# Nine up-projection slabs of a gated feed-forward as 2x2 block products: seven products of sums for eight

## The diff under test

Slabs 2 to 10 of each layer no longer compute `W^T h` tile by tile. A slab's weights are four blocks: gate half and value half, each split in two by the contraction (features 0 to 3 and 4 to 7 of `hT`, four tiles each). The activations are four blocks: the same two feature halves by two token halves. The result is four blocks too, gate and value by the two token halves. Eight block products become seven (`one` to `seven`), each of eight matmuls with 128 columns, on sums of blocks:

- Four sums of token blocks (`tsum`) are made once a layer by GpSimd.
- Four sums of weight blocks (`wsum`, 128x1024 each) are made for each slab, two by GpSimd and two by VectorE, into three rotating sets in the part of the ring that the experts used before.
- Products accumulate in three banks a slab (A, B, D). ScalarE copies A after `one`, D after `five` and A after `six` into SBUF (`held`); VectorE adds these copies to a bank in three small adds; the last block is copied by ScalarE. All four blocks land in `upc` in SBUF, from which VectorE now runs the convolution.
- On TensorE, the last three products of slab j-1 stand between those of slab j. The last slab's are put between parts of the first down slab, whose matmuls keep their number and shape.
- A ring slot is refilled once product `four` and all four weight sums of its slab are done. VectorE's loop now runs the convolution two slabs behind.

The core of the diff:

```diff
+        tsum = A3.view[:, 17920:17920 + 2048].rearrange("p (n k c) -> p n k c", n=4, k=4)
+        held = A3.view[:, 14336:14336 + 1536].rearrange("p (n b i c) -> p n b i c", n=3, b=2, i=2)
+        upc = cat.rearrange("p k t -> p (k t)").rearrange("p (b j t) -> p b j t", b=2, j=4)
+        wsum = ringflat[:, 3 * SLAB:].rearrange("p (b n q) -> p b n q", b=3, n=4)
+        FIRST_SUMMED = 2
+        LAST_UP = FFT // 2 - 1
+        order = [(n, FIRST_SUMMED) for n in ("one", "two", "five", "six")]
+        for j in range(FIRST_SUMMED + 1, LAST_UP + 1):
+            order += [("one", j), ("two", j), ("seven", j - 1), ("five", j), ("six", j), ("four", j - 1), ("three", j - 1)]
+        order += [(n, LAST_UP) for n in ("seven", "four", "three")]
+        product_at = {step: n + 1 for n, step in enumerate(order)}
...
-                for j in range(2, FFT // 2):
-                    w2 = up_slab(j)
-                    for v in range(2):
-                        tiles(ph3, ("up", j, v), [(half(i), lambda k, i=i: w2[:, v, k, i * P:(i + 1) * P], h)
-                                                  for i in range(2)], KT)
-                for j in range(FFT // 2):
+                for j in range(FIRST_SUMMED):
                     last_unit3[where3[("up", j)]] = ("up", j, 1)
+
+                def raw(j, v, k):
+                    return up_slab(j)[:, v, 4 * k:4 * k + 4, :]
+
+                def summed(j, n):
+                    m = j - FIRST_SUMMED
+                    pe.wait_ge(S("weights_summed" if n < 3 else "weights_summed_late"),
+                               due("weights_summed", 2 * m + (n + 1) % 2 + 1))
+                    return wsum[:, m % 3, n - 1, :].rearrange("p (k c) -> p k c", k=4)
+
+                def product(b, w4, b4, first=False, end=False):
+
+                    for i in range(2):
+                        for k in range(4):
+                            last = mm(PS[:, b, th(i)], w4[:, k, th(i)], b4[:, k, :], start=(first and i == 0 and k == 0),
+                                      stop=(end and i == 1 and k == 3), skip_group_check=True)
+                    last.then_inc(S("up_products"), 1)
+
+                def one_and_two(j):
+
+                    b = ph3.hold(pe, ("A", j))
+                    product(b, raw(j, 0, 0), hT[:, 0:4, th(0)], first=True)
+                    b = ph3.hold(pe, ("B", j))
+                    product(b, raw(j, 0, 1), hT[:, 4:8, th(0)], first=True, end=True)
+
+                def seven(j):
+
+                    pe.wait_ge(S("held_copied"), held_due(j, 3))
+                    product(ph3.place(("A", j)), summed(j, 3), tsum[:, 2])
+
+                def five_and_six(j):
+
+                    b = ph3.hold(pe, ("D", j))
+                    w4 = summed(j, 1)
+                    if j == FIRST_SUMMED:
+                        pe.wait_ge(S("tokens_summed"), due("tokens_summed", 4))
+                    product(b, w4, tsum[:, 0], first=True)
+                    w4 = summed(j, 2)
+                    pe.wait_ge(S("held_copied"), held_due(j, 1))
+                    product(ph3.place(("A", j)), w4, tsum[:, 1])
+
+                def four(j):
+
+                    pe.wait_ge(S("fourth_read"), due("fourth_read", j - FIRST_SUMMED + 1))
+                    product(ph3.place(("A", j)), raw(j, 1, 1), tsum[:, 3], end=True)
+
+                def three(j):
+
+                    pe.wait_ge(S("held_copied"), held_due(j, 2))
+                    product(ph3.place(("D", j)), summed(j, 4), hT[:, 4:8, th(1)], end=True)
+
+                for j in range(FIRST_SUMMED, FFT // 2):
+                    one_and_two(j)
+                    if j > FIRST_SUMMED:
+                        seven(j - 1)
+                    five_and_six(j)
+                    if j > FIRST_SUMMED:
+                        four(j - 1)
+                        three(j - 1)
...
+                def down_slab(j, fs):
+
+                    w = slab3("down", j // 4, 4, D)
+                    pe.wait_ge(S("gated"), due("gated", (j + 4) // 2))
+                    for f in fs:
+                        for k in range(4):
+                            last = mm(PS[:, banks[f // 2], half(f % 2)], w[:, k, f * P:(f + 1) * P], gated[:, j + k, :],
+                                      start=(f % 2 == 0 and j + k == 0), stop=False, skip_group_check=True)
+                    return last
+
+                down_slab(0, range(4))
+                seven(LAST_UP)
+                down_slab(0, range(4, 6))
+                four(LAST_UP)
+                three(LAST_UP)
                 if l + 1 == LAYERS:
                     b_xo = [ph3.bank(pe, ("xo", 0, g)) for g in range(2)]
                 banks.append(ph3.bank(pe, ("down", 3)))
-                for j in range(0, 16, 4):
-                    w = slab3("down", j // 4, 4, D)
-                    pe.wait_ge(S("gated"), due("gated", (j + 4) // 2))
-                    for f in range(KT):
-                        for k in range(4):
-                            last = mm(PS[:, banks[f // 2], half(f % 2)], w[:, k, f * P:(f + 1) * P], gated[:, j + k, :],
-                                      start=(f % 2 == 0 and j + k == 0), stop=False, skip_group_check=True)
-                    last.then_inc(S("down_read"), 1)
+                down_slab(0, range(6, KT)).then_inc(S("down_read"), 1)
+                for j in range(4, 16, 4):
+                    down_slab(j, range(KT)).then_inc(S("down_read"), 1)
...
+                        elif SL3[before][0] == "up":
+                            n = SL3[before][1] - FIRST_SUMMED + 1
+                            sp.wait_ge(S("up_products"), products_due("four", SL3[before][1]))
+                            sp.wait_ge(S("weights_summed"), due("weights_summed", 2 * n))
+                            sp.wait_ge(S("weights_summed_late"), due("weights_summed_late", 2 * n))
...
+                for j in range(FIRST_SUMMED, FFT // 2 + 2):
+                    if j - 2 >= FIRST_SUMMED:
+                        act.wait_ge(S("value_conv"), due("value_conv", j - 2 - FIRST_SUMMED + 1))
+                        gelu(j - 2)
+                    if j < FFT // 2:
+                        for n, (step, at) in enumerate((("one", "A"), ("five", "D"), ("six", "A"))):
+                            act.wait_ge(S("up_products"), products_due(step, j))
+                            A(held[:, n, j % 2], two(ph3.place((at, j))), ACT.Copy).then_inc(S("held_copied"), 1)
+                    if FIRST_SUMMED < j <= FFT // 2:
+                        act.wait_ge(S("up_products"), products_due("four", j - 1))
+                        b = ph3.place(("A", j - 1))
+                        A(upc[:, (j - 1) % 2, 2:4, th(0)], two(b), ACT.Copy).then_inc(psum_free[b], 1)
...
+                def up_conv(j, v, srcs):
+
+                    return conv([gcv[:, j % 2, 2 * v + i, :] for i in range(2)], srcs,
+                                [[ffn_tap(q_, FFT * v + 2 * j + i) for q_ in range(FFN_CONV)] for i in range(2)])[-1]
...
+                def sum_weights_late(j):
+
+                    m = j - FIRST_SUMMED
+                    i = where3[("up", j)]
+                    dve.wait_ge(ll[i % 3], total3[i % 3] * l + loads3[i])
+                    if m >= 3:
+                        dve.wait_ge(S("up_products"), products_due("three", j - 3))
+                    quarter = ring[:, i % 3, :].rearrange("p (v k q) -> p v k q", v=2, k=2)
+                    V.tensor_tensor(wsum[:, m % 3, 2, :], quarter[:, 0, 0, :], quarter[:, 1, 0, :], ALU.subtract)\
+                        .then_inc(S("weights_summed_late"), 1)
+                    dve.wait_ge(S("weights_summed"), due("weights_summed", 2 * m + 2))
+                    V.tensor_tensor(wsum[:, m % 3, 3, :], quarter[:, 0, 1, :], wsum[:, m % 3, 1, :], ALU.subtract)\
+                        .then_inc(S("weights_summed_late"), 1)
+
+                two = lambda b: PS[:, b, 0:T].rearrange("p (i c) -> p i c", i=2)
+                for j in range(FIRST_SUMMED, FFT // 2 + 2):
+                    m = j - 2
+                    if m >= FIRST_SUMMED:
+                        dve.wait_ge(S("held_copied"), held_due(m, 3))
+                        dve.wait_ge(S("up_products"), products_due("three", m))
+                        b = ph3.place(("D", m))
+                        V.tensor_tensor(upc[:, m % 2, 0:2, th(1)], held[:, 2, m % 2], two(b), ALU.add).then_inc(psum_free[b], 1)
+                        ph3.freed(dve, ("D", m))
+                        dve.wait_ge(S("gated"), due("gated", m - 1))
+                        up_conv(m, 0, [upc[:, m % 2, i, :] for i in range(2)]).then_inc(S("value_conv"), 1)
+                        ph3.freed(dve, ("A", m))
+                        dve.wait_ge(S("fourth_read"), due("fourth_read", m - FIRST_SUMMED + 1))
+                        link(up_conv(m, 1, [upc[:, m % 2, 2 + i, :] for i in range(2)]))
+                    if FIRST_SUMMED < j <= FFT // 2:
+                        dve.wait_ge(S("held_copied"), held_due(j - 1, 2))
```

(93 more changed lines are left out.)

## What the kernel has to compute

```python
def conv_geglu_ffn(h, w_up, conv_w, w_down):
    up = causal_depthwise_conv(h @ w_up, conv_w)      # w_up: 1024 x 5632, three taps over the tokens
    gate, val = jnp.split(up, 2, axis=-1)
    return (jax.nn.gelu(gate, approximate=True) * val) @ w_down
```

## The kernel as it stood

| | us |
|---|---|
| median of 3 runs | 1811.91 |
| lowest, highest | 1811.27, 1812.07 |
| profiled execution, its time | 1812.99 |
| profiled execution, its span | 1811.2 |
| TensorE busy in the span | 1743.7 (96%) |
| TensorE weight loads | 1322.5 (73%) |
| VectorE busy | 632.1 (35%) |
| ScalarE busy | 290.1 (16%) |
| GpSimd busy | 72.3 (4%) |

### Its profile

The page is one execution under the profiler, slowest core; times in us unless marked ns, Lnnn a source line. Parts: engine busy times, 40 slices in busy tenths (PEclk is TensorE's granted clock), DMA queues, the critical chain, the costliest instruction groups (busy, mean ns, idle before and its releaser), DMA issues.

```text
span 1811.2 us, 23200 instructions
## 1 busy us (share of the span) xinstructions
PE 1743.7 (96%) x10024; PEld 1322.5 (73%) x10024; DVE 632.1 (35%) x1304; ACT 290.1 (16%) x452; POOL 72.3 (4%) x86
## 2 busy tenths in 40 slices
PE   6999899989999999999999999999999999999997
PEld 2447788884544545454798889888899898998887
DVE  3007433141111111110287535444047844454403
ACT  2003302030000000000124322000012432100001
POOL 4000000000000000000102200000000210000000
PEclk8999999999999999999999999999999999999999
DMA  9772313556999999999443023544334302254440
GB/s 349 266 275 94 139 47 111 203 201 288 428 428 428 428 428 427 427 427 428 144 166 114 12 83 96 184 147 174 122 112 141 109 31 93 94 181 145 139 163 24
DMA packets 116704, 375.66 MB, mean 207 GB/s; under 512 B 12714, under 2 KB 62226, under 8 KB 101136
## 3 DMA queue, kind: packets, MB, share of 16 engines
q1 hardware_dynamic: 115236, 373.54, 53.8%
q0 software_dynamic: 1216, 0.89, 0.2%
q10 hardware_dynamic: 172, 0.05, 0.0%
HBM read 373.41 MB, written 1.05 MB: 207 GB/s over the span
## 4 chain that ended last, share of the span: by engine, by line
PE 75%; DMA 16%; DVE 7%; ACT 1%; issue 1%; SPq 0%; DVEq 0%
PE PS L552 39%; DMA ring<-in_moe_w_dram 14%; PE PS L865 8%; PE PS L1320 6%; PE PS L1287 3%; PE PS L1262 3%; PE PS L1329 2%; PE PS L896 2%; PE PS L773 2%; PE PS L977 1%; DMA ring<-in_w_in_dram 1%; DVE arena L2239 1%; PE PS L838 1%; PE PS L587 1%; PE PS L986 1%
## 5 line engine op out<-in xcount | busy, mean ns | idle before, releaser
L552 PE MATMUL PS<-arena,ring 128*128 128x256 f32 (+1 forms) x2496 | 561.7, 387 | 2.7 <-DMA ring<-in_w_in_dram 1.7
L552 PEld LDWEIGHTS PS<-arena,ring 128*128 128x128 f32 x2496 | 473.7, 191 | 84.9 <-issue 18.0
L865 PE MATMUL PS<-ring,arena 128*64 128x512 f32 x1024 | 225.1, 593 | 7.9 <-DMA ring<-in_moe_w_dram 6.7
L865 PEld LDWEIGHTS PS<-ring,arena 128*64 128x64 f32 x1024 | 74.2, 137 | 155.6 <-issue 155.5
L896 PE MATMUL PS<-ring,arena 128*64 128x512 f32 x512 | 113.4, 595 | 0.5 <-ACT arena L1631 0.5
L1320 PE MATMUL PS<-arena,ring 128*128 128x256 f32 x512 | 110.8, 379 | 0.0
L2239 DVE SCALAR_TENSOR_TENSOR arena<-PS,colsL,arena 128x255 f32<-128x255 f32 (+2 forms) x248 | 108.1, 477 | 4.4
L1320 PEld LDWEIGHTS PS<-arena,ring 128*128 128x128 f32 x512 | 97.3, 190 | 13.2
L2237 DVE TENSOR_SCALAR arena<-PS,colsL 128x256 f32<-128x256 f32 x112 | 49.0, 479 | 152.9 <-PE PS L552 138.7
L552 PE MATMUL PS<-arena 128*128 128x128 f32 (+3 forms) x704 | 87.4, 282 | 6.8 <-DVE arena L2450 3.3
L2157 DVE TENSOR_TENSOR arena<-arena,PS 128x512 f32<-128x512 f32 x16 | 16.9, 1053 | 215.0 <-PE PS L865 215.0
(11 more groups left out here) (377 smaller groups left out, 1618.2 us busy)
## 6 DMA issues: line engine op xcount, KB each, us to landing
ring<-in_moe_w_dram SPq DMA_DIRECT2D x96, 2048.0 KB, 16.5
ring<-in_w_in_dram SPq DMA_DIRECT2D x23, 2048.0 KB, 8.3
ring<-in_ffn_w_up_dram SPq DMA_DIRECT2D x44, 1024.0 KB, 7.1
ring<-in_w_mod_dram SPq DMA_DIRECT2D x24, 1024.0 KB, 9.8
ring<-in_ffn_w_down_dram SPq DMA_DIRECT2D x10, 2048.0 KB, 7.8
ring<-in_w_out_dram SPq DMA_DIRECT2D x4, 2048.0 KB, 7.8
ring<-in_w_gla_br_dram SPq DMA_DIRECT2D x2, 2048.0 KB, 8.5
ring<-in_w_o_dram SPq DMA_DIRECT2D x2, 2048.0 KB, 8.7
```

The costliest lines, as they stand in the source:

```text
L552: last = mm(PS[:, b, place] if not isinstance(place, tuple) else PS[place[0], b, place[1]], lhsT(k), rhs(k), start=(k == 0), stop=(k == K ...
L865: last = mm(PS[e * SLOTS:(e + 1) * SLOTS, 4 + j, :], hg[:, k, e * SLOTS:(e + 1) * SLOTS], expert_slab(2 * j + e, KT)[:, k, :], start=(k == ...
```

## Expected

TensorE was taken to bound the wide up slabs: 13.85 us removed and 12.73 added a slab save 20.1 us over nine slabs in two layers, less some 3 us for product ends; likeliest 1794 us, range 1788 to 1810.

## Measured

The edit saved 1.2% of the run time.

| | before | after |
|---|---|---|
| median, us | 1811.99 | 1790.22 |
| lowest, highest | 1811.27, 1813.49 | 1789.41, 1794.85 |
| ratio to before, 95% interval | | 0.9884 [0.9866, 0.9902] |
| span of the profiled execution | 1811.2 | 1788.3 |
| TensorE busy | 1743.7 | 1718.6 |

The account below looks back on a forecast made before the run.

Parts of the forecast that it names:

- The direction and the mechanism: Wide up slabs: TensorE sets the time; replacing 32 matmuls of 256 columns by 56 of 128 saves 1.12 us a slab.
- the price: Products of slabs 2 to 10: a 128-column matmul is 5% dearer per column, so less than an eighth of time goes.
- First term: Summed slabs on TensorE: a 128-column record takes 114 ns, so 112 added records cost 12.73 us a slab.
- Second term: Ends of the 126 products, where TensorE waits on other engines' semaphores: some 3 us given back.
- The helpers' load: Summed slabs: VectorE needs 9.7 us a slab, GpSimd 4.7, or 9.4 at half speed, within 12.7 us.
- The strongest way to the other side: Sums slow VectorE and GpSimd; VectorE's slab reaches 14.5 us and paces TensorE, about 1824 us; slower overall given 0.14.
- latency: Joints before products: by code order each sum and copy is ready two to three us before the product needing it.

## Review

### Why the prediction was right, and which of its terms were off

**The direction and the mechanism held.** The prediction said that TensorE sets the time in the wide up slabs, that 32 matmuls of 256 columns a slab are exchanged for 56 of 128, and that the kernel gains what those records differ by, with all other work off the path: 1794 us, range 1788 to 1810. Measured were 1790.22 us after 1811.99, -21.8 us, ratio 0.9884 [0.9866, 0.9902]. The main cause of the gain is this exchange: in the profile, where each matmul shows as two records, TensorE lost 1152 records of 256 columns, 249.1 us, and gained 2016 of 128 columns, 226.1 us. That is -23.0 us, and the profiled span fell by 22.9.

**It splits into a price and a gain.** With all eight products kept, but as 128-column matmuls, the old kernel took 1820.64 us: short matmuls cost 8.7 us. Seven products in place of eight, with all their sums and copies, then bring 30.4 us. The prediction had this shape ("An eighth of the arithmetic goes, but the short matmul is 5% dearer per column"). It overstated the price: two records of 111.7 ns against one of 216 are 3.4%.

**First term mis-sized: the 128-column record.** The prediction took 114 ns, the busy time of a group divided by its records. That group ran in several separate stretches, and each stretch's last record adds its whole length (275 ns, where the next would have started after 112). In the 960 unbroken records of the change one takes 111.7 ns. Over 2016 records the difference is 229 against 226 us.

**Second term mis-sized: the joints between products.** The prediction gave back 3 us for 126 places where TensorE waits on another engine's semaphore. They cost nothing that can be seen: 60 products follow each other in 107.2 us with no idle time, and eight-matmul products run at the same 112 ns a record as the sixteen-matmul units of the first two slabs, which kept the old form. A wait whose semaphore had already risen was free here.

**What paces a short record.** The prediction did not ask. With only 64 of the 128 columns in every product, half the work, the kernel took 1789.6 us in one execution and the records still 111.6 ns, with the weight loads busy throughout. Another group of the changed kernel, with 128 columns on weights 64 wide, takes 61 ns a record. So a short float32 record goes by the width of its weights, and at 128 columns or fewer the weight load is what paces it, as far as these rows show.

**The helpers' load was off, without harm.** The prediction gave VectorE 9.7 us a slab. Measured were 11.8 us of a 12.5 us period over four slabs, and 98% of the time over two. With all four weight sums on VectorE and none on GpSimd it needed 11.1 us, two sums of 1.22 more included; so its own work in the change is about 8.7 us, 1.0 less than predicted, and some 3.1 us are time in which GpSimd's instructions held it up: 0.69 us became 2.85, 1.22 became up to 3.38. By the Trainium skill, "SBUF — State Buffer", section "Who interferes with whom", the pair's shared ports go to one instruction as a whole; this trace agrees. The prediction's budget allowed for slowing on GpSimd alone, at half speed, and named VectorE's only as a risk. GpSimd's two sums took 2.60 and 2.87 us on average instead of 2.36, and VectorE paid most.

**The strongest way to the other side was real and near.** The prediction named VectorE and GpSimd slowing each other until VectorE paces TensorE. They do slow each other, and of a 12.5 us period VectorE had 0.7 us left, where the prediction's budget gave 3. That the path stayed free is therefore partly luck. In the profiled execution of a kernel with the same loop, changed only behind its end, TensorE did wait once inside the loop, for 0.89 us. With two more sums a slab on VectorE beside GpSimd the kernel took 1839.72 us, with TensorE waiting 33.1 us for VectorE, and losing some 17.7 us more at a lower clock after the waits. The same count of VectorE operations without GpSimd's sums cost nothing, 1788.71 us.

**Why no latency showed.** The prediction read from the code that each copy and sum is ready two to three us before its product. For the small add on VectorE that the fourth product of each slab waits for, the trace bears it out: it was done 1.8 to 2.9 us before, in each of eight slabs of the first layer. The slack of the other joints was not worked out one by one. One place is shown by experiment: with the last slab's three products run directly after the loop, TensorE waited 4.08 us in each layer and the kernel took 1800.14 us. The down-projection matmuls between them are part of the gain, 9.9 us of it.

### What to carry to other kernels

Seven products for eight pay where TensorE is busy throughout and other engines are half idle, but price the shorter matmul first: halving the columns cost 3.4% here, and a second halving would have given nothing back, since at 64 columns a record takes what it takes at 128. Read the price of a record from an unbroken stretch (time from start to start over the records between), not from a group's busy time. When two helpers share the new work, look at both in the trace in order of time: VectorE and GpSimd took turns on these sums, and VectorE doing all of them was as fast and left it more room. Look also for the joint with the least slack, here VectorE's small add before a slab's fourth product, with 1.8 to 2.9 us: a helper busy for some 95% of the time was harmless until an operation was held for longer than that.

### What the runs showed of the hardware that was not expected

- VectorE and GpSimd hold each other up for whole instructions in either direction: a 0.69 us gate took 2.85 us, a 2.35 us GpSimd sum 3.38 us. With two GpSimd sums in a row, two convolution operations of 0.48 us took 2.57 and 2.56, one held by each sum. VectorE's adds with an operand in PSUM did not show it (0.42 us throughout).
- A wait of about 4 us on TensorE cost more than itself: behind one of 4.32 us the granted clock read 0.50 over the 3.6 us that followed, and behind one of 4.08 us 32 records took 5.28 us in place of 3.73. Behind a wait of 0.89 us it read 1.00.
- A float32 matmul record on 128x128 weights took 111.6 ns with 64 columns and 111.7 ns with 128, against 216 ns with 256. On weights 64 columns wide a record of 128 columns took 61 ns.
